# A two-layer hybrid encoder on one core: where the places are spread, and what a product waits for

### What is the reference?

```python
for i in range(DEPTH):                       # DEPTH = 2
    a = rms_norm(h, attn_norm[i])
    z = a @ w_in[i]                          # 1024 x 1952
    c_q, c_kv, k_rope, dq, dk, dv = jnp.split(z, offsets, axis=-1)
    o_mla = mla_group(...)                   # 8 heads, low-rank q and kv
    o_diff = diff_group(...)                 # 4 heads, two softmax maps each
    h = h + jnp.concatenate([o_mla, o_diff], axis=-1) @ w_out[i]
    m = rms_norm(h, ffn_norm[i])
    h = h + hierarchical_moe(m, ...)         # 4 groups x 8 experts, the top group, then its top 2
    gate = jax.nn.sigmoid(rms_norm(h, ple_norm[i]) @ w_ple_gate[i])
    h = h + gate * (p[i] @ w_ple_proj[i])
```

### Which lines change?

Five things change. `places` is moved from the first block to the second, behind its `gate_up`; VectorE takes the result over after the first `hidden` instead of before it, and two semaphores (`s_off`, `s_key`) keep the banks apart. The products that read `aT` wait for VectorE's half before the first product and for ScalarE's half before the fifth, in place of both before the first. Route products do the same. The first tile of either layer's start that ScalarE normalised is, in layer 0, normalised by VectorE. One product whose result nobody reads (`spare(2)`) is put ahead of the first softmax maps' turns.

```diff
--- before.py
+++ after.py
@@ -468,6 +468,8 @@
         s_keysT = stage("keysT", 1)
         s_step = stage("step", 1)
         s_wrow = stage("wrow", 1)
+        s_key = stage("key_copied", 1)
+        s_off = stage("offsets_read", 1)
         s_disp = stage("disp", KD)
         s_dv = stage("dv", len(DVE_K))
         s_da = stage("da", len(ACT_K))
@@ -776,7 +778,6 @@
                 square(0, 0, j)
             for j in range(2, 4):
                 square(0, 0, j)
-            norm_tile(0, 0)
             later_loads()
             act.wait_ge(loaded["gain"], 16)
             evac(0, 0, 0)
@@ -1052,9 +1053,10 @@
                 stt(out=mstat[:, t:t + 1], in0=ssh[:, 2 * t + 1:2 * t + 2], scalar=1.0 / D, in1=mhalf[:, t:t + 1],
                     op0=ALU.mult, op1=ALU.add).then_inc(s_ms.sem, 1)
 
-            def norm_tile(l, k):
-                dve.wait_ge(*s_rs.at(l, TT * k + 2))
-                ts(hn[:, 1, :], h[:, 1, :], rstd[:, 1:2], None, ALU.mult).then_inc(s_hn1.sem, 1)
+            def norm_tile(l, k, t=1):
+
+                dve.wait_ge(*s_rs.at(l, TT * k + t + 1))
+                ts(hn[:, t, :], h[:, t, :], rstd[:, t:t + 1], None, ALU.mult).then_inc((s_hn1 if t else s_hn0).sem, 1)
 
             def evac(l, n_, t):
 
@@ -1081,6 +1083,7 @@
             for l in range(DEPTH):
                 if l == 0:
                     mean(0, 0, 0)
+                    norm_tile(0, 0, 0)
                     mean(0, 0, 1)
                     norm_tile(0, 0)
                     dve.wait_ge(loaded["gain"], 16)
@@ -1391,7 +1394,9 @@
 
 
                 e32r = cst[:, C_E32:C_E32 + NE]
-                link(stt(out=keyed[:, 0, :], in0=e32r, scalar=float(BLK), in1=off, op0=ALU.mult, op1=ALU.subtract))
+                stt(out=keyed[:, 0, :], in0=e32r, scalar=float(BLK), in1=off, op0=ALU.mult,
+                    op1=ALU.subtract).then_inc(s_off.sem, 1)
+                dve.wait_ge(*s_off.at(l))
                 link(tt(keyed[:, 1, :], before_e[:, :], e32r, ALU.subtract))
                 link(ts(keyed[:, 1, :], keyed[:, 1, :], float(NE - 1), float(BLK), ALU.add, ALU.mult))
                 for j in range(2):
@@ -1419,10 +1424,13 @@
                         step[:, :, :].unsqueeze(3).broadcast_to([P, 2, TT, NTAB]), ALU.is_equal))
                 tt(inblk, inblk, place[:, 2:4, :].unsqueeze(3).broadcast_to([P, 2, TT, NTAB]),
                    ALU.mult).then_inc(s_keys.sem, 1)
-                dve.wait_ge(*s_keysT.at(l))
-                cp(wrow, PS[:, 7, 0:NTAB]).then_inc(s_wrow.sem, 1)
-                link(ts(key, PS[:, 6, :].rearrange("p (c t) -> p c t", c=2), cst[:, C_ROW:C_ROW + 1], None,
-                        ALU.subtract))
+                def row_keys():
+
+                    dve.wait_ge(*s_keysT.at(l))
+                    cp(wrow, PS[:, 7, 0:NTAB]).then_inc(s_wrow.sem, 1)
+                    ts(key, PS[:, 6, :].rearrange("p (c t) -> p c t", c=2), cst[:, C_ROW:C_ROW + 1], None,
+                       ALU.subtract).then_inc(s_key.sem, 1)
+                    dve.wait_ge(*s_key.at(l))
 
                 dve.wait_ge(*s_ctl.at(l))
                 rounds_, before = round_counts(dve)
@@ -1460,6 +1468,8 @@
 
                 for r in range(REGIONS):
                     hidden(before, r)
+                    if r == 0:
+                        row_keys()
                     if r >= 1:
                         output_rows(before, 0, r - 1)
                 with dve.Fori(1, rounds_) as i:
@@ -1534,9 +1544,12 @@
                 for _ in range(n):
                     mm(PS[:, b, 0:cols], ones, iota_slot[:, 0:cols], start=True, stop=True)
 
-            def aT_ready(l, n_, t):
-                pe.wait_ge(*s_aTv.at(l, 2 * n_ + t + 1))
-                pe.wait_ge(*s_aTs.at(l, 2 * n_ + t + 1))
+            def aT_ready(l, n_, t, k):
+
+                if k == 0:
+                    pe.wait_ge(*s_aTv.at(l, 2 * n_ + t + 1))
+                if k == 4:
+                    pe.wait_ge(*s_aTs.at(l, 2 * n_ + t + 1))
 
             pe.wait_ge(loaded["ident"], 16)
             for l in range(DEPTH):
@@ -1547,6 +1560,8 @@
                     n = SPLITS[c][1] - SPLITS[c][0]
                     w = slots(ITEM[l, f"z{c}"], KD, n)
                     for k in range(KD):
+                        if c == 0:
+                            aT_ready(l, 0, t, k)
                         ins = mm(PS[:, b, 0:n], aT[:, k, t * P:(t + 1) * P], w[:, k, :], start=(k == 0),
                                  stop=(k == KD - 1))
                     return ins
@@ -1580,7 +1595,6 @@
                         if c == 0:
                             if t == 1:
                                 turn_tile(l, 0, hn, 1)
-                            aT_ready(l, 0, t)
                         ins = projection(c, t, b + t)
                     ins.then_inc(s_z.sem, 1)
                     used()
@@ -1693,6 +1707,7 @@
                 pe.wait_ge(*s_hTv.at(l, 5))
                 pe.wait_ge(*s_hTs.at(l, 5))
                 scores(2)
+                spare(2)
                 for m in range(0, 16, 2):
                     turn(m)
                     turn(m + 1)
@@ -1714,6 +1729,8 @@
 
                     w = slots(ITEM[l, f"out{c}"], KD, CB)
                     for k in range(KD):
+                        if c == 0:
+                            aT_ready(l, 1, t, k)
                         ins = mm(bank(4 + 2 * t + c), aT[:, k, t * P:(t + 1) * P], w[:, k, :], start=(k == 0),
                                  stop=(k == KD - 1))
                     ins.then_inc(s_out.sem, 1)
@@ -1721,14 +1738,14 @@
                 def route(t):
 
                     for k in range(KD):
+                        aT_ready(l, 2, t, k)
                         ins = mm(PS[:, 4 + t, 0:NG + NE], aT[:, k, t * P:(t + 1) * P], w_rt[:, l, k, :],
                                  start=(k == 0), stop=(k == KD - 1))
                     ins.then_inc(s_rl.sem, 1)
 
-                aT_ready(l, 1, 0)
                 out_part(0, 0)
                 out_part(0, 1)
-                aT_ready(l, 1, 1)
+                aT_ready(l, 1, 1, 0)
                 pe.wait_ge(loaded["ple"], 16 * (l + 1))
                 for k in range(2):
                     for t in range(TT):
@@ -1739,7 +1756,6 @@
                 out_part(1, 1)
                 used()
                 used()
-                aT_ready(l, 2, 0)
                 route(0)
                 turn_tile(l, 2, h, 1)
                 pe.wait_ge(loaded["proj"], 16 * (l + 1))
@@ -1754,7 +1770,6 @@
                     ins.then_inc(s_pj.sem, 1)
 
                 proj_part(0)
-                aT_ready(l, 2, 1)
                 route(1)
                 for j in range(1, 4):
                     proj_part(j)
@@ -1824,6 +1839,8 @@
                 def turn_gu(it, r, first):
 
                     pe.wait_ge(s_gur, nth(it, r))
+                    if first and r == 0:
+                        pe.wait_ge(*s_off.at(l))
                     if not (first and r == 0):
                         pe.wait_ge(s_hid, nth(it, r - 1))
                     for k in range(KF):
@@ -1857,11 +1874,13 @@
 
                 for r in range(REGIONS):
                     gate_up(before, r, first=(r == 0))
-                    if r == 0:
+                    if r == 1:
                         places()
                     if r >= 2:
                         combine(before, r - 2, start=(r == 2))
                     turn_gu(before, r, True)
+                    if r == 1:
+                        pe.wait_ge(*s_key.at(l))
                     if r >= 1:
                         down(before, r - 1)
                 with pe.Fori(1, rounds_) as i:
@@ -1880,19 +1899,19 @@
 
                     wg = slots(ITEM[l, f"gate{c}"], KD, CB)
                     for k in range(KD):
+                        if c == 0:
+                            aT_ready(l, 3, t, k)
                         ins = mm(bank(2 * t + c), aT[:, k, t * P:(t + 1) * P], wg[:, k, :], start=(k == 0),
                                  stop=(k == KD - 1))
                     ins.then_inc(s_gt.sem, 1)
 
                 turn_tile(l, 3, h, 0)
                 spare(GU_BANK, 1, SEQ)
-                aT_ready(l, 3, 0)
                 arrival(pe, ITEM[l, "gate0"])
                 gate_part(0, 0)
                 turn_tile(l, 3, h, 1)
                 arrival(pe, ITEM[l, "gate1"])
                 gate_part(0, 1)
-                aT_ready(l, 3, 1)
                 gate_part(1, 0)
                 if l + 1 < DEPTH:
                     turn_tile(l + 1, 0, hn, 0)
```

### What does the profiler show before the change?

How to read it: one execution, slowest core, us unless ns; L and a number is a source line. 1 busy time by engine, 2 the same in 40 slices (tenths; PEclk the granted TensorE clock), 3 DMA queues, 4 the chain that set the end, 5 groups by cost and what they waited for, 6 DMA issues and landing times.

```text
span 875.2 us, 13563 instructions
## 1 busy us (share of the span) xinstructions
PE 831.3 (95%) x4714; PEld 470.6 (54%) x4714; DVE 315.4 (36%) x853; ACT 264.4 (30%) x618; POOL 58.7 (7%) x65
## 2 busy tenths in 40 slices
PE   5999999989999999998999989999999999999997
PEld 3444764655555555554444468556555555555543
DVE  1554851742222222223222558228222222222232
ACT  2213642422232232233310246223222322222230
POOL 0333000000000000000042210010000000000000
PEclk9999999989999999999999989999899999999999
DMA  9651000979999999999144400039799999999941
GB/s 337 224 187 54 13 1 0 405 306 423 420 422 422 423 422 422 421 422 397 68 171 178 144 13 1 1 121 423 305 421 420 421 423 421 422 421 422 417 158 48
DMA packets 47730, 243.81 MB, mean 279 GB/s; under 512 B 4048, under 2 KB 6736, under 8 KB 22864
## 3 DMA queue, kind: packets, MB, share of 16 engines
q1 hardware_dynamic: 46848, 242.35, 68.4%
q10 hardware_dynamic: 848, 1.03, 0.3%
HBM read 242.31 MB, written 1.05 MB: 278 GB/s over the span
## 4 chain that ended last, share of the span: by engine, by line
PE 80%; DVE 8%; DMA 6%; issue 2%; ACT 2%; POOL 1%; SPq 0%; DVEq 0%; ACTq 0%; POOLq 0%
PE PS L1808 23%; PE PS L1550 13%; PE PS L1840 12%; PE PS L1852 7%; PE PS L1883 6%; PE PS L1717 6%; PE PS L1517 6%; DMA ring<-in_w_up 5%; PE PS L1775 2%; PE PS L1558 1%; PE PS L1565 1%; PE PS L1649 1%; DVE mx L1186 1%; ACT aT L771 1%; DMA h<-in_x 1%
## 5 line engine op out<-in xcount | busy, mean ns | idle before, releaser
L1808 PE MATMUL PS<-ring,aT 128*64 128x256 f32 x1984 | 229.7, 385 | 0.6 <-DMA ring<-in_w_up 0.6
L1808 PEld LDWEIGHTS PS<-ring,aT 128*64 128x64 f32 x1984 | 144.5, 139 | 101.5 <-issue 40.6
L1840 PE MATMUL PS<-ring,ocat 128*64 128x512 f32 x512 | 123.5, 604 | 0.0
L1550 PE MATMUL PS<-ring,aT 128*128 128x512 f32 (+1 forms) x256 | 110.2, 587 | 6.4 <-ACT aT L771 4.0
L1433 DVE TENSOR_TENSOR ocat<-ocat,PS 128x128 f32<-128x128 f32 x64 | 18.4, 288 | 211.0 <-ACT ocat L936 207.6
L1550 PEld LDWEIGHTS PS<-ring,aT 128*128 128x128 f32 x256 | 48.9, 195 | 64.9 <-issue 64.9
L932 ACT ACTIVATE ocat<-PS 128x256 f32<-128x256 f32 x64 | 24.5, 384 | 176.7 <-PE PS L1808 176.7
L1852 PE MATMUL PS<-pdt,tok 64*128 64x512 f32 x496 | 74.7, 419 | 1.1 <-DVE tok L1458 1.1
L926 ACT ACTIVATE pdt<-PS,aT 128x512 fp32r<-128x512 f32 x62 | 42.7, 688 | 104.6 <-PE PS L1840 104.6
L1852 PEld LDWEIGHTS PS<-pdt,tok 64*128 64x128 f32 x496 | 42.0, 184 | 31.5 <-issue 23.1
L1883 PE MATMUL PS<-ring,aT 128*128 128x512 f32 x128 | 55.9, 593 | 1.7 <-DVE aT L1063 1.7
(11 more groups left out here) (260 smaller groups left out, 797.0 us busy)
## 6 DMA issues: line engine op xcount, KB each, us to landing
ring<-in_w_gate SPq DMA_DIRECT2D x64, 1024.0 KB, 14.1
ring<-in_w_up SPq DMA_DIRECT2D x64, 1024.0 KB, 16.1
ring<-in_w_down SPq DMA_DIRECT2D x64, 1024.0 KB, 16.2
ring<-in_w_in SPq DMA_DIRECT2D x6, 2048.0 KB, 13.5
ring<-in_w_out SPq DMA_DIRECT2D x4, 2048.0 KB, 9.3
ring<-in_w_ple_gate SPq DMA_DIRECT2D x4, 2048.0 KB, 19.7
ring<-in_w_in SPq DMA_DIRECT2D x2, 1664.0 KB, 14.4
w_proj<-in_w_ple_proj SPq DMA_DIRECT2D x2, 1024.0 KB, 11.6
```

The lines of the kernel that those rows point to most:

```text
L1550: ins = mm(PS[:, b, 0:n], aT[:, k, t * P:(t + 1) * P], w[:, k, :], start=(k == 0), stop=(k == KD - 1))
L1808: ins = mm(PS[half * BLK:(half + 1) * BLK, GU_BANK, 0:FF], xb, w[half][:, k, :], start=(k == 0), stop=(k == KD - 1))
L1840: ins = mm(PS[half * BLK:(half + 1) * BLK, bank_, :], hT[:, r % 2, k, :], w[:, k, half * CB:(half + 1) * CB], start=(k == 0), stop=(k == K ...
```

### How fast was the old version?

| what | value |
|---|---|
| median of 3 runs | 870.72 us (869.6 to 877.15) |
| the profiled execution | 877.01 us |
| its span | 875.2 us |
| TensorE busy | 831.3 us, 95% of the span |
| VectorE busy | 315.4 us, 36% |
| ScalarE busy | 264.4 us, 30% |
| read from memory | 242.31 MB, 278 GB/s over the span |
| mean granted TensorE clock | 0.988 |

### Faster or slower?

The edit saved 1.4% of the run time.

The changed kernel takes 860.67 us (median of 4 executions, 860.07 to 862.1) against 873.87 us for the kernel before beside it (869.6 to 877.15). The ratio is 0.986, with a 95% interval of 0.9822 to 0.9897: 13.2 us, or 1.4%, faster. So its profiled execution (877.01 us, 0.988) shows more low clock than a typical one has. Its median also depends on how many of either kind there are: two of these four took 869.6 and 870.72 us and two 877 us, and 25 later ones have a median of 871.72 us.

What follows compares the result with a forecast made beforehand. TensorE, busy 95% of the span, was taken as the bound, with the weight stream as tight in the expert stage. The sum was 870.7 - 10.4 - 4 - 0.3 + 0.5 = 856.5 us, range 852 to 863.

Steps and rivals of the forecast that it cites:

- the low clock: Behind the first block's idle stretch: clock 0.58 for about six microseconds, second block's gate and up products 2.75 us longer; expected gone.
- The term for the places: Expert stage, places moved behind the second block: wait and low clock go, about 5.2 us a layer, 10.4 us in both.
- the places would cover the wait for ScalarE's copy: Second block: the moved places stay as work and fill TensorE's wait for ScalarE's copy, as in the first block.
- the stream would follow: Expert stage: with the second block's products some 7 us earlier, the weight stream's gap closes and it ends about 5.5 us earlier.
- The split waits: Input projection's three waits of 4.0 us nearly vanish, and parts of shorter ones at the output projection: about 4 us gained.
- The first tile's normalisation on VectorE: First tile: normalising it on VectorE gives some 0.3 us.
- The idle product: It fills a wait of TensorE and costs at most 0.5 us a layer, counted as 0.5 us in all.

### Why was the prediction right, and where its terms were off?

The forecast was 856.5 us with a range of 852 to 863, against 870.7 us then known for the kernel before. The measured 860.67 us lies inside, and the gain of 13.2 us beside the kernel before is close to the 14.2 us forecast. That closeness is in part luck: the kernel before had a median of 870.72 us over three executions when the sum was made, 873.87 us with a fourth and 871.72 us over 25 later ones. From 870.72 us the gain is 10.1 us, from 871.72 us it is 11.1 us. The mechanism was right, the waits and the low clock behind one of them, but the largest term was too large.

**The main cause is the move of the places, and half of it is TensorE's clock.** In the kernel before TensorE stood still for 2.4 to 2.5 us in each layer until VectorE had computed the places; then the granted clock fell to 0.50, and the next 16 gate and up products took 5.90 and 6.20 us where they take 3.6 us at a clock of 1.00. With the places put back alone the changed kernel took 868.04 us, 7.4 us more than its 860.67. With the places put back and idle products filling the halt it took 864.33 us, with a mean clock of 0.999 to 1.000. So some 3.7 us are the low clock and 3.7 us the wait, either to about 1 us, as the times were not measured together; in single traces the low clock is the larger part, 4.9 us against 3.0. By the Trainium skill, "TensorE: Matmul & The Clock Gate", Part 1 on the HAM clock gate, "the default state is throttled, and activity releases the throttle". The traces agree: they show two levels, 0.50 and 1.00 of full speed, and the idle products, which compute nothing that is used, keep the upper one.

**The term for the places was too large: 10.4 us forecast, 7.4 us measured.** It was twice 5.2 us, the whole wait (2.4 us) and the whole difference of the second block's products to a later block's (2.75 us) in each layer. Three things made it smaller.

- The forecast said that the places would cover the wait for ScalarE's copy, and counted no new wait. There is one: VectorE must copy the spread places before TensorE may overwrite their bank with the `down` of the first block, so between the end of the places (186.93 us) and that product (188.06 us) TensorE has only a short turn to do and stands still for 0.8 us, in each layer. Two thirds of the wait were won, not all of it.
- The profile from which the low clock was priced is of an execution with more of it than usual (877.01 us, mean clock 0.988; the median is 873.87). The same halt cost 1.5 us of slower gate and up products in one layer and 2.6 us in the other of a single trace, when the places were put back. All eight executions of that kernel have a mean clock of 0.994 or 0.995. What the forecast left out works the other way: the products of the places themselves ran partly at the low clock, and took 2.5 and 2.8 us before against 1.9 us now.
- In layer 0 the weight stream took back 1.1 us. The third block came 5.9 us earlier and the last one 4.8 us, with 1.0 us of waits for the last blocks' weights. In the trace of the same kernel without its idle product layer 0 lost nothing and layer 1 1.1 us, so the stream takes back about 1 us in one of the layers. The forecast that the stream would follow is right in the main: its share in the stretch behind the first blocks rose from 0.33 to 1.02, and most of the gain stayed.

**The split waits gave the 4 us that were forecast, only half of it from where it was forecast.** Here the products that read a turned tile wait for VectorE's half first and for ScalarE's half only before the fifth. With this alone the kernel before fell from 871.72 to 867.49 us (ratio 0.9928, 0.9891 to 0.9966). The three waits of 4.0 us in all at the input projection did not all go: the first turned into a wait for the projection's weights, which land at 13.07 us. About 1.0 us a layer came from the second tile there, the rest, 0.9 us a layer by the traces, from short halts at the output projection, the route products and the gate.

**The first tile's normalisation on VectorE gave no time that the traces show.** The forecast had 0.3 us. TensorE turns the tile a little earlier (its first wait fell from 9.2 to 8.0 us) and then waits 3.2 us for the weights; the second tile's turn starts at 21.16 us, against 21.03 before. In the other traces it starts anywhere from 20.7 to 22.1 us with this part and at 21.9 or 22.0 us without it. No run had this part alone.

**The idle product was forecast to cost 0.5 us, and no cost shows.** The attention of layer 1, from its first scores to the output projection, took 40.35 us in the profiled execution of the kernel before, where the clock is 0.50 for 6 us behind a halt, and 37.38 us in that of the changed kernel. But without the product the changed kernel's trace has 37.37 us there and no fall either. So that the product keeps the clock up is not shown: added alone to the kernel before it made no difference (ratio 0.9997, 0.9967 to 1.0026), and without it the changed kernel took 862.23 against 860.67 us, with overlapping ranges. What lets the clock fall there in some executions and not in others stays open.

**The sum.** The parts that were run apart, 7.4 us for the places and 4.2 us for the split waits, make 11.6 us. The gain is 13.2 us against the 873.87 us measured beside the changed kernel and 11.1 us against the 871.72 us of the 25 later executions, so a remainder for the other parts cannot be told from the scatter of the kernel before.

### What carries over to other kernels?

Where TensorE waits for another engine's long chain of small operations, price the halt together with the granted clock of the stretch behind it: here the two were worth about the same. Move the product that waits to where the chain has ended, and then look for the wait that its result brings, since the bank has to be read before it is overwritten. If it cannot be moved, idle products as long as the halt returned the clock's half here, and they must be sized by how fast such products follow one another in the chain of waits, not by the mean duration of an instruction.

### What did the runs show of the hardware that was not expected?

- A halt of TensorE of 2.4 us is followed by a fall of the granted clock to 0.50 at slightly different points: the 16 products behind it took from 4.92 to 6.21 us in different layers and kernels, against 3.6 us. The shorter halts at the first maps of layer 1 (busy 0.41 and 0.21 us in two stretches of 1 us in the kernel before) were followed by a fall in two of the four traces without the idle product.
- A float32 product shows as two matmul instructions in the profile. For one of 512 columns either has a mean duration of 593 to 605 ns, but they overlap: eight of them, four products, took 3.63 us at full clock, 0.91 us a product.
- At the start of the kernel the granted clock reads 1.00, yet the first eight products of 416 columns took 7.59 to 8.90 us in the eight traces and the next eight 5.82 to 5.85 us. The first eight start between 12.5 and 13.4 us and end between 20.7 and 22.1 us, and the earlier start does not always give the earlier end.
